# Mixture-of-experts stage on one core: transposes placed one by one between the 512-column products

## The edit

The group of four or eight transposes becomes single ones. `split_product` counts its matmuls (`step`, 1 to 24) and calls a function after each. In an up product the four transposes of the block's gated rows come after matmuls 2, 4, 6 and 8; in the last up product the first half of the token rows also comes after matmuls 14, 16, 18 and 20. In down product 5 the second half of the token rows comes after matmuls 2, 4, 6 and 8, and the gated rows of block 6 after 12, 13, 14 and 15. The waits go with the first transpose of each four, the increments with the last.

```diff
--- before.py
+++ after.py
@@ -1176,9 +1176,9 @@
                 pe.wait_ge(free[b], banks.uses(b))
 
 
-            def split_product(n, m, j, out, x_hi_lo, chunks, between=None):
-
-
+            def split_product(n, m, j, out, x_hi_lo, chunks, woven=None):
+
+                step = 0
                 for q in range(2):
                     i = 2 * PRODUCTS.index((m, j)) + q
                     pe.wait_ge(*lo_parts(n, i))
@@ -1190,9 +1190,11 @@
                                 ins = mm(dst, x_hi_lo[xa][kk], wcols,
                                          start=(m < 2 or j == 0) and kk == 0 and (xa, wa) == (0, 0),
                                          stop=(m < 2 or j == STAGES - 1) and kk == 2 * chunks - 1 and wa == 1)
-                    ins.then_inc(moe_used, 1)
-                    if q == 0 and between is not None:
-                        between()
+                                step += 1
+                                if step == 12 * (q + 1):
+                                    ins.then_inc(moe_used, 1)
+                                if woven is not None:
+                                    woven(step)
 
             def scatter(i, done):
 
@@ -1217,53 +1219,68 @@
                                  moe_rows[:, (4 * half + k) * P:(4 * half + k + 1) * P], ident)
                     ins.then_inc(moe_gathered, 1)
 
-            def rows_transpose(n, loads):
-
-                pe.wait_ge(moe_rows_in, loads * 16)
-                for half in range(2):
-                    if half:
-                        pe.wait_ge(*primed(moe_hT, n * STAGES - 1))
-                    for k in range(4):
-                        ins = tr(bank[7 - half][:, k * P:(k + 1) * P],
-                                 moe_rows[:, (4 * half + k) * P:(4 * half + k + 1) * P], ident)
+            def row_transpose(n, loads, half, k):
+
+                if (half, k) == (0, 0):
+                    pe.wait_ge(moe_rows_in, loads * 16)
+                if (half, k) == (1, 0):
+                    pe.wait_ge(*primed(moe_hT, n * STAGES - 1))
+                ins = tr(bank[7 - half][:, k * P:(k + 1) * P],
+                         moe_rows[:, (4 * half + k) * P:(4 * half + k + 1) * P], ident)
+                if k == 3:
                     ins.then_inc(moe_gathered, 1)
 
             def expert(n, loads, last, r=None):
 
                 pe.wait_ge(*primed(moe_xT, n * 2 + 2))
 
-                def product(m, j):
+                def product(m, j, woven=None):
 
                     pe.wait_ge(*primed(moe_silu if m == 0 else moe_h, n * STAGES + max(j - 1, 0)))
                     split_product(n, m, j, lambda w: [(bank[2 * m + j % 2][:, :], w)],
-                                  [[moe_x[i][:, k, :] for k in range(KD)] for i in range(2)], KD // 2)
-
-                def hidden_transpose(j):
-                    pe.wait_ge(*primed(moe_h, n * STAGES + (j + 1)))
-                    if j:
-                        pe.wait_ge(*primed(moe_hT, n * STAGES + j))
-                    if j == STAGES - 1 and not last:
-                        pe.wait_ge(*primed(moe_xT, n * 2 + 3))
-                    b = hidden_bank(j, last)
-                    for c in range(4):
-                        ins = tr(bank[b][:, c * P:(c + 1) * P], moe_hid[j % 2][:, c * P:(c + 1) * P], ident)
-                    ins.then_inc(moe_tr, 1)
-
-                def down_product(j, between=None):
+                                  [[moe_x[i][:, k, :] for k in range(KD)] for i in range(2)], KD // 2, woven)
+
+                def hidden_transpose(j, c):
+                    if c == 0:
+                        pe.wait_ge(*primed(moe_h, n * STAGES + (j + 1)))
+                        if j:
+                            pe.wait_ge(*primed(moe_hT, n * STAGES + j))
+                        if j == STAGES - 1 and not last:
+                            pe.wait_ge(*primed(moe_xT, n * 2 + 3))
+                    ins = tr(bank[hidden_bank(j, last)][:, c * P:(c + 1) * P], moe_hid[j % 2][:, c * P:(c + 1) * P], ident)
+                    if c == 3:
+                        ins.then_inc(moe_tr, 1)
+
+                def up_woven(j):
+
+                    def woven(step):
+                        if 2 <= step <= 8 and step % 2 == 0:
+                            hidden_transpose(j, step // 2 - 1)
+                        if j + 2 == STAGES and not last and 14 <= step <= 20 and step % 2 == 0:
+                            row_transpose(n + 1, loads, 0, step // 2 - 7)
+                    return woven
+
+                def down_woven(step):
+
+                    if not last and 2 <= step <= 8 and step % 2 == 0:
+                        row_transpose(n + 1, loads, 1, step // 2 - 1)
+                    if 12 <= step <= 15:
+                        hidden_transpose(STAGES - 1, step - 12)
+
+                def down_product(j, woven=None):
                     pe.wait_ge(*primed(moe_hT, n * STAGES + (j + 1)))
                     if j == 0:
                         pe.wait_ge(*primed(moe_yc, n * 2))
                     split_product(n, 2, j,
                                   lambda w: [(bank[4 + hf][:, :], w[:, hf * HALF:(hf + 1) * HALF]) for hf in range(2)],
                                   [[moe_hidT[j % 2][i][:, k * P:(k + 1) * P] for k in range(4)] for i in range(2)], 2,
-                                  between)
+                                  woven)
 
 
                 product(0, 0)
                 product(1, 0)
                 product(0, 1)
-                hidden_transpose(0)
-                product(1, 1)
+                product(1, 1, up_woven(0))
                 down_product(0)
                 if last:
                     pe.wait_ge(moe_Gsel, 1 if r is None else r + 1)
@@ -1275,11 +1292,8 @@
                     if j + 1 < STAGES:
                         product(0, j + 1)
                     if j + 1 < STAGES:
-                        hidden_transpose(j)
-                        product(1, j + 1)
-                        if j + 2 == STAGES and not last:
-                            rows_transpose(n + 1, loads)
-                    down_product(j, (lambda: hidden_transpose(STAGES - 1)) if j + 2 == STAGES else None)
+                        product(1, j + 1, up_woven(j))
+                    down_product(j, down_woven if j + 2 == STAGES else None)
 
             def expert_round(r):
```

## What the kernel has to compute

```python
def moe_swiglu(h, w_router, b_router, we_gate, we_up, we_down):
    ...
    out = jnp.zeros_like(h)
    for e in range(N_EXPERTS):
        out = out + combine[..., e:e + 1] * swiglu(h, we_gate[e], we_up[e], we_down[e])
    return out
```

## Where the time went without the edit

| | |
|---|---|
| median of 3 runs | 1896.75 us (1895.49 to 1904.26) |
| span of the profiled execution | 1889.9 us |
| TensorE busy | 1789.1 us, 95% |
| VectorE busy | 1289.9 us, 68% |
| ScalarE busy | 1083.9 us, 57% |
| GpSimd busy | 175.3 us, 9% |
| read from memory | 480.46 MB, 263 GB/s over the span |

### Profiler output for the unedited kernel

How to read it: one execution, slowest core, us unless ns; L and a number is a source line. 1 busy time by engine, 2 the same in 40 slices (tenths; PEclk the granted TensorE clock), 3 DMA queues, 4 the chain that set the end, 5 groups by cost and what they waited for, 6 DMA issues and landing times.

```text
span 1889.9 us, 23799 instructions
## 1 busy us (share of the span) xinstructions
PE 1789.1 (95%) x8733; PEld 1416.4 (75%) x8733; DVE 1289.9 (68%) x1239; ACT 1083.9 (57%) x1070; POOL 175.3 (9%) x169
## 2 busy tenths in 40 slices
PE   7988988999998987989899999999999999999996
PEld 6776554999997965454688888888888888888874
DVE  5534244444436794353789888898888988889895
ACT  5433333332315466532677877778777787777673
POOL 4220010000002940010100000000000000000010
PEclk9989999999998988999899999999999999999999
DMA  9542326644435543326699999999999999999993
GB/s 308 169 160 62 123 95 213 194 134 155 139 121 176 208 140 101 123 91 231 226 385 367 387 387 366 395 366 387 387 367 395 367 387 386 367 395 368 387 385 136
DMA packets 236753, 497.88 MB, mean 263 GB/s; under 512 B 15010, under 2 KB 46898, under 8 KB 236669
## 3 DMA queue, kind: packets, MB, share of 16 engines
q1 hardware_dynamic: 223645, 479.11, 70.5%
q0 software_dynamic: 4544, 13.57, 2.0%
q10 hardware_dynamic: 8496, 4.33, 0.8%
HBM read 480.46 MB, written 17.35 MB: 263 GB/s over the span
## 4 chain that ended last, share of the span: by engine, by line
PE 83%; DVE 9%; DMA 3%; ACT 3%; issue 2%; POOL 1%; SPq 0%; DVEq 0%; ACTq 0%; POOLq 0%
PE bank L1190 46%; PE bank L1062 8%; PE bank L559 7%; PE bank L1082 3%; PE bank L593 3%; DVE bank L2946 2%; PE bank L592 2%; PE bank L1249 1%; DMA big<-in_we_down 1%; PE bank L654 1%; PE bank L800 1%; PE bank L549 1%; PE bank L744 1%; DMA small_ring<-in_we_down 1%; PE bank L1077 1%
## 5 line engine op out<-in xcount | busy, mean ns | idle before, releaser
L1768 ACT ACTIVATE big_r<-small_ring 128x2048 fp32r<-128x2048 f32 x248 | 471.0, 1915 | 136.0 <-DMA small_ring<-in_we_up 46.2
L3089 DVE TENSOR_TENSOR small_ring_r<-small_ring,big_r 128x2048 fp32r<-128x2048 f32 x192 | 436.7, 2288 | 36.2 <-ACT big_r L1768 35.5
L1190 PE MATMUL bank<-big_r,hT_r 128*128 128x512 f32 x1024 | 384.6, 393 | 1.6 <-DVE kM_r L3095 1.6
L1190 PE MATMUL bank<-small_ring_r,hT_r 128*128 128x512 f32 x768 | 301.3, 392 | 0.0
L1190 PE MATMUL bank<-big_r,kM_r 128*128 128x512 f32 x704 | 274.6, 390 | 0.0
L3089 DVE TENSOR_TENSOR big_r<-big,small_ring_r 128x2048 fp32r<-128x2048 f32 x96 | 219.3, 2290 | 40.0 <-ACT small_ring_r L1768 39.9
L1190 PEld LDWEIGHTS bank<-big_r,hT_r 128*128 128x128 f32 x1024 | 192.7, 188 | 41.3 <-issue 1.8
L1768 ACT ACTIVATE small_ring_r<-big 128x2048 fp32r<-128x2048 f32 x96 | 183.2, 1915 | 51.3 <-DMA big<-in_we_up 28.1
L1190 PEld LDWEIGHTS bank<-small_ring_r,hT_r 128*128 128x128 f32 x768 | 144.5, 188 | 29.9
L1190 PEld LDWEIGHTS bank<-big_r,kM_r 128*128 128x128 f32 x704 | 132.7, 188 | 26.8
L1768 ACT ACTIVATE big_r<-big 128x2048 fp32r<-128x2048 f32 x59 | 113.2, 1919 | 41.9 <-DMA big<-in_we_up 12.9
(11 more groups left out here) (421 smaller groups left out, 3008.3 us busy)
## 6 DMA issues: line engine op xcount, KB each, us to landing
small_ring<-in_we_gate SPq DMA_DIRECT2D x80, 1024.0 KB, 5.9
small_ring<-in_we_up SPq DMA_DIRECT2D x64, 1024.0 KB, 5.6
big<-in_we_down SPq DMA_DIRECT2D x64, 1024.0 KB, 5.7
big<-in_we_up SPq DMA_DIRECT2D x48, 1024.0 KB, 6.6
small_ring<-in_we_down SPq DMA_DIRECT2D x48, 1024.0 KB, 5.8
big<-in_we_gate SPq DMA_DIRECT2D x32, 1024.0 KB, 5.4
small_ring<-in_w_gate SPq DMA_DIRECT2D x11, 1024.0 KB, 5.4
small_ring<-in_w_up SPq DMA_DIRECT2D x11, 1024.0 KB, 7.9
```

The lines of the kernel that those rows point to most:

```text
L1190: ins = mm(dst, x_hi_lo[xa][kk], wcols, start=(m < 2 or j == 0) and kk == 0 and (xa, wa) == (0, 0), stop=(m < 2 or j == STAGES - 1) and kk ...
L1768: return A(out, in_, ACT.Copy)
L3089: V.tensor_tensor(low[i % PRING], raw[i % PRING], high[i % PRING].bitcast(F32), ALU.subtract) \
```

## Timing with the edit

Slower: a run takes 0.65% more time than it did.

The changed kernel takes 1907.41 us (median of 9, 1905.58 to 1911.72), the kernel before 1895.91 us (median of 9): ratio 1.0065, 95% interval 1.0052 to 1.0077. The change costs 0.65%, some 12 us.

A forecast was written before the change was run, and what follows sets the result against it. TensorE's issue was taken to bound the first seven experts. Seven times 1.77 us (1.62 at the end plus 5 x 0.03) is 12.4, plus 0.2 for the last expert: 12.6 over 1896.75, so 1909.4 us, range 1899 to 1916.

The forecast's parts named there:

- wait ahead of the last transposes: Last down product with transposes: TensorE waits 1.0 us for VectorE's gating and first token subtraction before the last hidden transposes.
- distance between experts: Equal points of successive experts would lie 120.3 us apart in place of 118.5.
- Price of a lone transpose: One transpose between two 512-column products on TensorE: taken as 0.125 us, bounded by 0.057 and 0.15.
- rival in which both loads hide: Around a lone transpose on TensorE both weight loads hide, so it costs 0.057 us: 1893 us in all; chance 0.08.
- Inner blocks: Blocks j = 0 to 4: about 0.03 us more per group of four; later ScalarE and VectorE work costed at nothing.
- rival in which VectorE does not catch up: Within a block VectorE stays behind, reaching the expert's end over 1.5 us late: 6 us more, 1916; chance 0.08.
- The end: End of each of seven experts: late token transposes delay ScalarE, then VectorE, so the last down product starts 1.62 us later.
- The second wait: Last hidden transposes wait 1.0 us for VectorE; TensorE then arrives about 1151.7, short of 1152.15, so hidden.
- the first chain: Expert's end: last token transpose, ScalarE's copy and weight piece, VectorE's subtraction and low part, last down product at about 1152.15.
- The last expert: Eighth expert, without token rows, its waits hiding part of the issue cost: 0.2 us more.
- unchanged within 0.5 us: Sign to look for in the changed profile: the last expert's time unchanged within 0.5 us.
- issue-only rival: The end-of-expert chain has unseen slack, leaving only TensorE's own issue, about 2.5 us: 1899 us; chance 0.12.

The follow-up runs named there:

- experiment 10: The kernel before, unchanged, profiled a second time: 118.51 us between experts again; last expert 127.1 us, where the first profile has 124.1.
- experiment 7: Changed kernel, all transposes still alone, ScalarE's and VectorE's queues reordered at the end of an expert: ratio 1.0012 to the kernel before, 118.81 us between experts in most.
- experiment 1: Changed kernel with only the inner blocks' transposes alone, those at the end of an expert grouped again: 118.69 us between experts, ratio 1.0000 to the kernel before.
- experiment 2: Changed kernel with groups of four back ahead of the up products of blocks 0 to 4, only the end alone: 120.27 us between experts, ratio 1.0060.
- experiment 3: Changed kernel with the second half of the token rows back ahead of the down product as a group of four: 120.28 us between experts.
- experiment 4: Changed kernel with block 5's gated rows back as a group ahead of the last up product: 120.42 us between experts.
- experiment 5: Changed kernel with both block 5's gated rows and the second half of the token rows back as groups: 118.77 us between experts, ratio 1.0006 to the kernel before.
- experiment 9: Kernel before with, in the last expert alone, block 6's gating ahead of two weight pieces in VectorE's queue: 1891.14 us, ratio 0.9970 to the kernel before.

## Review

### Why the prediction was right, point by point

The forecast was 1909.4 us, 12.6 more than before; measured are 0.65% or 12.3 us by the ratio. In the profiles the seven experts hold 13.1 us more (844.2 against 831.1 from the first product of the first expert to that of the last); the rest of the 17.2 us between the spans is 1.4 us ahead of the experts and 2.8 in the last one, whose scatter experiment 10 shows. The 13.1 and the 12.3 agree within the ratio's interval, 9.9 to 14.6 us; that the sum came within 0.3 us of the ratio's figure is in part luck, since the prediction was 0.16 us an expert short.

The end of an expert, in microseconds from the start of block 5's transposes or of the up product that now holds them (1137.81 before, 1140.92 after):

| step | predicted | measured |
|---|---|---|
| down product starts | 6.44 | 6.44 |
| last token transpose ends | 8.90 | 8.89 |
| ScalarE copies it | 8.95 | 8.93 |
| VectorE's weight subtraction starts | 11.39 | 11.36 |
| low part of the hidden rows starts | 13.60 | 13.57 |
| last down product starts | 14.34 | 14.38 |
| ScalarE's copy of block 5's hidden rows | 2.51 | 2.58 |
| wait ahead of the last transposes, by the starts | 1.0 | 1.10 (recorded 0.93) |
| distance between experts | 120.3 | 120.44 |

- **Price of a lone transpose.** I took 0.125 between 0.057 and 0.15. Experiment 7 gives 0.125, experiment 1 0.128. The last transpose of a group was the right row to read it from. The rival in which both loads hide is ruled out by the loads themselves. The Trainium skill (TensorE: Matmul & The Clock Gate, Back-to-back issue gap) gives about 56 ns for an isolated 128-column matmul and about 81 ns in a stream with its loads. No transpose here meets either: 108 ns behind another, 125 alone.
- **Inner blocks.** Costed at 0.03 a block and otherwise nothing: 0.036, no wait (experiment 1). The rival in which VectorE does not catch up did not happen.
- **The end.** Predicted 1.62 an expert; experiment 2, which has the end alone, gives 1.76. Most of the 0.14 between comes behind the start of the last down product, which was predicted to 0.04: from there to the next expert it was 5.44 us before (1155.97 - 1150.53) and is 5.57 now (1160.87 - 1155.30). Of these 0.13 us, 0.10 are the single step behind the wait (1155.30 to 1155.64), where the weight load is exposed; the sum had no term for that.
- **The second wait.** Called late but not last, and short of the first by 0.4 us. TensorE arrived 0.34 us before its data by the starts (recorded as 0.17), so that margin was called nearly right. But it is not what is gained by undoing the first chain, for VectorE's own queue was nearer: experiments 3 and 4 show that each chain alone holds the time to 0.2 us. That VectorE, late from the gating on, reaches the low part within 0.12 us of the other chain stood in the prediction's own figures (1147.18 and three steps of 0.60, against 1149.20) and was not drawn from them. The prediction's sum did not depend on it, but its wording, that one chain was behind the other, would have misled a repair: taking away only the chain named as the cause gives back 0.16 of 1.93 us.
- **The last expert.** 0.2 us was taken for it, without a working; the profile has 2.8 us more, which the scatter of 3 us covers. The term is not shown, and neither is "unchanged within 0.5 us".
- **All of the 1.93 us.** 0.30 for standing alone (experiment 7), 1.10 + 0.07 at the first wait, 0.34 + 0.10 at the second: 1.91. The recorded waits alone, 0.93 + 0.17, would leave a quarter of it open.
- **The issue-only rival**, 1899 us, is what experiments 5 and 7 made of the change by taking the waits away: 1.0006 and 1.0012.

### What to carry to other kernels

A short matmul between long ones has its own weight load hidden but exposes the next product's, so spreading four transposes costs slightly more than keeping them together. Moving an instruction to a later place costs what its consumers do next, in their own order: write the queue of each consumer down to the point where the result is needed, and look for the place with the least spare, here 0.36 us. When two chains end together, undoing one shows almost nothing (here 0.16 and 0.02 of 1.93 us); undo both, and then each. And read the cost of a wait from the starts around it: its row in the profile can hold less than half of it.

### What was not expected

- The interruption itself is cheap and not quite linear: 0.475 us for four in a row, 0.493 for two pairs, 0.511 for four alone, at 0.227 us a product.
- The kernel before had 0.3% in a place that the change did not touch: the last expert's gating stood behind two weight subtractions of 2.2 us each that nobody needed for another 4 to 6 us (experiment 9).
